# The gate and up products of the second feed-forward stage as seven half-size block products

## The chip, the cores and the metric

The kernel runs on one core of one Trainium2 chip. The metric is the device time of one launch in microseconds; the kernel before takes 2736.75 us (median of 3 runs, 2736.74 to 2738.9). All tensors are float32 in memory. A matrix product is made of three passes on TensorE, because each float32 operand is split into a high part (rounded to the engine's fp32r format) and a low part (what the rounding left out): high by high, high by low, low by high.

## The reference, cut to what matters

Two network blocks follow each other. The first has two feed-forward layers; the change is in the second of them:

```python
def swiglu(u, w13, w2):
    a, b = jnp.split(u @ w13, 2, axis=-1)
    return (jax.nn.silu(a) * b) @ w2

def half_ffn(h, shift, scale, gate, g_pre, g_post, w13, w2):
    u = modulate(rmsnorm(h, g_pre), shift, scale)
    return h + 0.5 * gate * rmsnorm(swiglu(u, w13, w2), g_post)
```

Here `u` has 512 tokens by 1024 features, `w13` is 1024 by 5632 (2816 gate columns, 2816 up columns) and `w2` is 2816 by 1024.

## The kernel before

All weights of the dense layers come in slots of 1 MB or less, in one order given by the table `STREAM`. A slot g has a parity p = g % 2, and with it one of two buffers `raw`, `whi`, `wlo` (128 partitions by 2048 float32) and a pair of PSUM banks. SyncE loads slot g when slot g-2 is split (`feed_sp`). GpSimd splits it (`feed_pool`): one multiply by one writes `whi` (L186), one subtraction writes `wlo` (L189), after the slot that used these buffers before has left TensorE. TensorE then runs 16 weight tiles by three passes (`three_pass`, L204 to L206). Four semaphores order this: `w_landed`, `w_hi`, `w_split`, `slot_done`, and a fifth, `acc_free`, says that PSUM banks were read.

`ffn` is the feed-forward stage. The hidden layer is done in two halves. Of each half, 11 slots `gu_b0` (or `gu_b1`) carry 128 gate and 128 up columns each, then 8 slots `dn_b0` (`dn_b1`) multiply by `w2`. In a gate and up slot TensorE makes gate and up, each 128 hidden features by 512 tokens, in the slot's two banks: 8 feature tiles by 3 passes by 2 outputs, 48 matmuls with 512 moving columns. Then ScalarE makes the silu of gate (L1271), VectorE multiplies it by up and frees the banks (L1306), ScalarE rounds the product (`hh`, L1277), and VectorE takes the low part (`hl`, L1312). These four run beside TensorE's next slot.

The stage begins with `JoinedNorm`, which makes `uh_b` and `ul_b`, the two parts of `u`, one 128-feature tile k after the other: three VectorE steps (L1062, L1073, L1082), two ScalarE steps (L1022, L1027), and VectorE's low part (L1066). TensorE's first slot follows it tile by tile. GpSimd has nothing to do in this time.

Of the kernel before, what the change touches and what calls it, by code (L numbers as in the profile page):

```python
# [149 lines left out]
def feed_ahead(e, b, more=0):  # L150

    upto = min(b + 1 + more, NSLOTS)
    pool, e.split_upto = (e.split_upto, upto), max(e.split_upto, upto)
    sp, e.loaded_upto = (e.loaded_upto, min(upto + 2, NSLOTS)), max(e.loaded_upto, min(upto + 2, NSLOTS))
    return sp, pool


def feed_sp(e, sp, span):

    tiles = {n: f for n, _, f in STREAM}

    def load(name, i, p, g, ihalf, ghalf):

        sp.wait_ge(e.w_split, g - 1)
        src = e.dram[name]
        sp.dma_start(e.raw[p][:, 0:tiles[name] * P],
                     src[i] if isinstance(i, int) else src[ds(i, 1)].rearrange("a p n -> p (a n)")  # L170
                     ).then_inc(e.w_landed[p], 16)

    slots(sp, *span, load)
# [755 lines left out]
class JoinedNorm:  # L929


    def __init__(self, e, name, sums, uh, ul, pre, g, ring_at, r1, r2, store=None, joint=True, third=None):
        self.e, self.st, self.sums, self.w, self.y, self.x = e, Stage(e, name), sums, sums.w, sums.y, sums.x
        self.uh, self.ul, self.pre, self.g, self.store, self.joint = uh, ul, pre, g, store, joint
        self.r1, self.r2, self.third = r1, r2, third
        w, sb, q = self.w, self.st.sb, self.w // NSTRIP
        self.R2, self.R1 = sb("r2s", [P, w], TMP), sb("r1s", [P, w], TMP + W * 4)
        self.sd1, self.inv1, self.a, self.b, self.c, self.d, self.sd2, self.inv2 = (
            sb(n, [P, q], TMP + 2 * W * 4 + m * W) for m, n in enumerate(
                ("sd1", "inv1", "a", "b", "c", "d", "sd2", "inv2")))  # L940
# [49 lines left out]
    def act(self, act):  # L990
# [25 lines left out]
            nc.scalar.activation(self.third[0][:, :], e.raw[r][:, :], ACT.Copy).then_inc(e.w_hi, 1)  # L1016
        for k in range(KT):
            act.wait_ge(self.t_ready, k + 1)
            if k >= 2:
                act.wait_ge(self.lo_ready, k - 1)  # L1020
            for c, s in parts_of(self.w):
                last = nc.scalar.activation(self.u[k % 2][:, c], self.t[k % 2][:, c], ACT.Identity,  # L1022
                                            scale=e.gs[:, self.pre, k, s:s + 1],
                                            bias=e.mods[:, 3 * self.pre * KT + k, s:s + 1])
            last.then_inc(self.u_ready, 1)
            act.wait_ge(self.u_ready, k + 1)
            nc.scalar.activation(self.uh[:, k, :], self.u[k % 2][:, :], ACT.Copy).then_inc(self.hi_ready, 1)  # L1027

    def dve(self, dve):
        e, V, q, done = self.e, self.e.nc.vector, self.w // NSTRIP, [0]  # L1030
# [32 lines left out]

        def lo(k):
            dve.wait_ge(self.hi_ready, k + 1)
            V.tensor_tensor(self.ul[:, k, :], self.u[k % 2][:, :], self.uh[:, k, :].bitcast(F32), ALU.subtract  # L1066
                            ).then_inc(self.lo_ready, 1)

        dve.wait_ge(self.r1_ready, 1)
# [102 lines left out]
def ffn(e, name, up, down, w, htiles, uh, ul, y, hid_at, front=None, late_load=None, cond=None, sums=None):  # L1172
# [3038 lines left out]
def program(nc, dram):  # L4211
# [31 lines left out]
    with one_block(e):  # L4243
# [20 lines left out]
        back_in.close()  # L4264
    uh, ul = at("uh_b", [P, KT, T], 0, F32R), at("ul_b", [P, KT, T], 16384, F32R)
    n3 = JoinedNorm(e, "n3", sums, uh, ul, 2, START["gu_b0"][0], MAIN + 123904, (e.bank[2 * (START["gu_b0"][0] % 2)],),
                    (e.bank[2 * (START["gu_b0"][0] % 2) + 1],), joint=False)
    Y2 = at("Y2", [P, KT, T], 107520)
    with one_block(e):
        post_sum = SquareSum(e, "s4", Y2, 6, sums.pick)  # L4270
        ffn(e, "fb", "gu_b", "dn_b", T, HTILES, uh, ul, Y2, MAIN + 32768, front=n3, sums=post_sum)
        xh, xl = at("xh", [P, KT, T], 0, F32R), at("xl", [P, KT, T], 16384, F32R)
        p3 = StripPost(e, "p3", post_sum, Y2, xh, xl, "gates2", (2, Y1), dram["h1"])
        QF, KF = at("QF", [P, DNH, T], 32768), at("KF", [P, DNH, T], 49152)
# [70 lines left out]
```

## Time and profile before

| | |
|---|---|
| median of 3 runs | 2736.75 us |
| span of the profiled execution | 2732.5 us |
| outside the span (median less span) | 4.25 us |
| TensorE matmul busy | 2583.3 us, 95% |
| GpSimd busy | 1322.8 us, 48% |
| VectorE busy | 1166.0 us, 43% |
| ScalarE busy | 757.4 us, 28% |

The page gives the busy time of each engine over the whole span. The stage in question lies between 1276 and 1652 us; its 22 gate and up slots run from 1280 to 1406 and from 1466 to 1586 us. A matmul's duration in the trace holds its way through the array, so that two that follow each other overlap; the step from one start to the next is what one costs.

### The profile page before, as it was taken

How to read it: one execution, taken by the hardware profiler on the slowest of the kernel's cores; microseconds unless marked ns; L12 is line 12 of the kernel's file. 1: busy time of each engine (PE TensorE's matmuls, PEld its weight loads, DVE VectorE, ACT ScalarE, POOL GpSimd, SP SyncE). 2: the span in 40 equal slices, each digit the busy share in tenths (PEclk: the TensorE clock that was granted, in tenths of full speed). 3: DMA queues.
4: the chain of work that ended last, by engine and by line, in shares of the span. 5: the costliest groups of instructions: out<-in, count | busy, mean ns of one | idle time of the engine just before them, and what ended most of it. 6: DMA issues, size and time to landing. Idle time of an engine off the chain costs nothing. (4 is left out here: it accounts for less than half of the span.)

```text
span 2732.5 us, 36022 instructions
## 1 busy us (share of the span) xinstructions
PE 2583.3 (95%) x14430; PEld 2204.8 (81%) x14430; DVE 1166.0 (43%) x1704; ACT 757.4 (28%) x1216; POOL 1322.8 (48%) x425
## 2 busy tenths in 40 slices
PE   7999999998999999998999998999989999969997
PEld 5888888887899788876888886878887898857775
DVE  5112101167764553026111215364435144359997
ACT  5111001135120432105100104334431012127774
POOL 1343455441563047673777775555427776610000
PEclk8999999999999999999999998999999999979999
DMA  7443121123321022232223224120012322539994
GB/s 296 185 185 144 65 77 61 62 97 118 111 77 64 1 96 77 77 142 78 92 79 113 87 84 192 64 76 1 1 63 93 124 93 93 185 130 395 374 373 172
DMA packets 52850, 334.60 MB, mean 122 GB/s; under 512 B 6660, under 2 KB 7684, under 8 KB 20016
## 3 DMA queue, kind: packets, MB, share of 16 engines
q1 hardware_dynamic: 51136, 327.02, 32.2%
q0 software_dynamic: 1584, 5.78, 0.5%
q8 instruction: 90, 1.47, 0.2%
q14 instruction: 40, 0.33, 0.0%
HBM read 314.41 MB, written 22.07 MB: 123 GB/s over the span
## 5 line engine op out<-in xcount | busy, mean ns | idle before, releaser
L186 POOL TENSOR_TENSOR whi<-raw,one_col 128x2048 fp32r<-128x2048 f32 (+2 forms) x155 | 515.8, 3328 | 857.9 <-PE bank L206 767.7
L189 POOL TENSOR_TENSOR wlo<-raw,whi 128x2048 fp32r<-128x2048 f32 (+2 forms) x155 | 676.7, 4366 | 12.1
L204 PE MATMUL bank<-uh_a,whi 128*128 128x512 f32 (+1 forms) x704 | 239.1, 340 | 0.0
L205 PE MATMUL bank<-ul_a,whi 128*128 128x512 f32 (+1 forms) x704 | 237.8, 338 | 0.0
L206 PE MATMUL bank<-uh_a,wlo 128*128 128x512 f32 (+1 forms) x704 | 237.5, 337 | 0.0
L3938 DVE TENSOR_TENSOR moe_wl<-moe_raw,moe_wh 128x2048 fp32r<-128x2048 f32 x84 | 189.4, 2282 | 7.2 <-DMA xs_scratch<-moe_tok,moe_dest 5.4
L3874 ACT ACTIVATE moe_wh<-moe_raw 128x2048 fp32r<-128x2048 f32 x84 | 159.8, 1912 | 25.6 <-PE bank L3849 19.7
L204 PEld LDWEIGHTS bank<-uh_a,whi 128*128 128x128 f32 x704 | 134.3, 191 | 18.3 <-issue 4.1
L204 PE MATMUL bank<-uh_b,whi 128*128 128x512 f32 x352 | 138.9, 394 | 8.1 <-DVE ul_b L1066 7.1
L206 PEld LDWEIGHTS bank<-uh_a,wlo 128*128 128x128 f32 x704 | 134.2, 191 | 14.3
L205 PEld LDWEIGHTS bank<-ul_a,whi 128*128 128x128 f32 x704 | 134.3, 191 | 14.0
L205 PE MATMUL bank<-ul_b,whi 128*128 128x512 f32 x352 | 137.9, 392 | 0.0
L206 PE MATMUL bank<-uh_b,wlo 128*128 128x512 f32 x352 | 137.9, 392 | 0.0
L3786 POOL DMA_INDIRECT out_dram<-moe_y,moe_rows x7 | 6.7, 951 | 264.0 <-DVE moe_y L3995 264.0
L1271 ACT ACTIVATE fa_sil<-bank 128x512 f32<-128x512 f32 x22 | 13.2, 599 | 395.7 <-PE bank L206 395.7
L204 PE MATMUL bank<-fa_hh,whi 128*128 128x512 f32 (+1 forms) x352 | 118.7, 337 | 1.0 <-DVE fa_hl L1312 1.0
L205 PE MATMUL bank<-fa_hl,whi 128*128 128x512 f32 (+1 forms) x352 | 118.4, 336 | 0.0
L206 PE MATMUL bank<-fa_hh,wlo 128*128 128x512 f32 (+1 forms) x352 | 118.3, 336 | 0.0
L204 PE MATMUL bank<-xh_r,whi 128*128 128x512 f32 x256 | 100.6, 393 | 5.9 <-POOL wlo L189 3.6
L206 PE MATMUL bank<-xh_r,wlo 128*128 128x512 f32 x256 | 99.7, 390 | 0.0
L205 PE MATMUL bank<-xl_r,whi 128*128 128x512 f32 x256 | 99.6, 389 | 0.0
L3821 PE MATMUL bank<-moe_wh,moe_xsh 128*128 128x512 f32 x224 | 90.9, 406 | 2.8 <-DVE moe_xsl L3944 2.8
(633 smaller groups left out, 6366.0 us busy)
## 6 DMA issues: line engine op xcount, KB each, us to landing
moe_raw<-moe_w_dram SPq DMA_DIRECT2D x84, 1024.0 KB, 7.4
cond_ring<-w_ada_dram SPq DMA_DIRECT2D x27, 1024.0 KB, 7.0
raw<-gu_a_dram SPq DMA_DIRECT2D x22, 1024.0 KB, 6.9
raw<-gu_b_dram SPq DMA_DIRECT2D x22, 1024.0 KB, 4.9
raw<-wqkv_dram SPq DMA_DIRECT2D x12, 1024.0 KB, 4.8
raw<-dn_a_dram SPq DMA_DIRECT2D x16, 704.0 KB, 4.1
raw<-dn_b_dram SPq DMA_DIRECT2D x16, 704.0 KB, 4.1
n_ada<-w_ada_dram SPq DMA_DIRECT2D x9, 1024.0 KB, 21.6
```

The costliest lines, as they stand in the source:

```text
L186: e.nc.gpsimd.tensor_tensor(e.whi[p][:, 0:f], e.raw[p][:, 0:f], e.one_col[:, 0:1].to_broadcast([P, f]), ALU.mult).then_inc(e.w_hi, 1)
L189: e.nc.gpsimd.tensor_tensor(e.wlo[p][:, 0:f], e.raw[p][:, 0:f], e.whi[p][:, 0:f].bitcast(F32), ALU.subtract).then_inc(e.w_split, 1)
L204: e.nc.tensor.matmul(out, wh, xh, start=first, stop=False)
L205: e.nc.tensor.matmul(out, wh, xl, start=False, stop=False)
L206: return e.nc.tensor.matmul(out, wl, xh, start=False, stop=last)
L1271: last = nc.scalar.activation(sil[p][:, 0:T], e.bank[2 * p][:, :], ACT.Silu)
L3786: nc.gpsimd.indirect_dma_start(out=e.dram["out"], out_offset=bass.IndirectOffsetOnAxis(ap=rows[r][:, :], axis=0), in_=Y[r][:, :], in_offse ...
L3821: nc.tensor.matmul(out, xsh[b % 2][:, k, :], w[:, cc], start=k == 0, stop=False)
L3874: nc.scalar.activation(wh[s % RING_W][:, :], raw[s % RING_RAW][:, :], ACT.Copy).then_inc(hi_done, 1)
L3938: nc.vector.tensor_tensor(wl[s % RING_W][:, :], raw[s % RING_RAW][:, :], wh[s % RING_W][:, :].bitcast(F32), ALU.subtract).then_inc(lo_done, 1)
```

## The change

Twenty of the 22 gate and up slots (all but the first two) no longer go through `pe_feature_major` but through the new class `Seven`; `ffn_seven` takes the place of `ffn` for this stage. Take one slot's weights as a 2 by 2 block matrix (gate or up; feature tiles 0 to 3 or 4 to 7), and the tokens as another (the same two halves of the features; tokens 0 to 255 or 256 to 511). A Strassen scheme (Winograd's form of it) makes the four output blocks from seven block products in place of eight. Each product is 4 weight tiles by 3 passes, 12 matmuls with 256 moving columns.

- **Weights.** GpSimd makes four sums and differences of weight blocks (128 by 512 each), `s[0]` to `s[3]`. Seven units (three raw blocks, four sums) are split into high and low parts: the high part always by ScalarE, the low part by VectorE for units 0 to 4 and by GpSimd for units 5 and 6. The units go through eight places in the old `whi` and `wlo` buffers (`lay_out`).
- **Tokens.** Four differences of token blocks (`t_raw`) are made by GpSimd while the norm runs, 16 operations of 128 by 256, which read the norm's `u`. That is now kept for all 8 tiles (`kept`) and no longer in two buffers. ScalarE and VectorE split them once.
- **Outputs.** Products 0 to 3 go to four half-wide regions in four banks, products 4 to 6 are added to three of them; VectorE mixes them by five additions of 128 by 256, three of which must be done before TensorE may add on.

The core of the diff, first the weights on GpSimd and the products on TensorE:

```diff
+    def pool_slot(self, pool, i):
+        ...
+        pool.wait_ge(e.w_landed[g % 2], 16 * (g // 2) + 16)
+        if i:
+            pool.wait_ge(self.lo_part, self.VECTOR * (i - 1) + 4)
+            pool.wait_ge(e.w_split, self.slot[i - 1] + 1)
+        G.tensor_tensor(s[0][:, :], a21, a22, ALU.add).then_inc(self.s_ready, 1)
+        pool.wait_ge(self.s_ready, 4 * i + 1)
+        G.tensor_tensor(s[1][:, :], s[0][:, :], a11, ALU.subtract).then_inc(self.s_ready, 1)
+        G.tensor_tensor(s[2][:, :], a11, a21, ALU.subtract).then_inc(self.s_ready, 1)
+        pool.wait_ge(self.s_ready, 4 * i + 3)
+        G.tensor_tensor(s[3][:, :], a12, s[1][:, :], ALU.subtract).then_inc(self.s_ready, 1)
+        pool.wait_ge(self.hi_part, 6 * i + 6)
+        self.low(G, i, 5).then_inc(self.lo_pool, 1)
+        pool.wait_ge(e.w_hi, g + 1)
+        pool.wait_ge(self.lo_part, self.VECTOR * (i + 1))
+        pool.wait_ge(self.lo_pool, i + 1)
+        self.low(G, i, 6).then_inc(e.w_split, 1)
+
+    def pe_slot(self, pe, g):
+        ...
+        for j, (out, first) in enumerate(((one, True), (six, True), (seven, True), (five, True),
+                                          (one, False), (seven, False), (five, False))):
+            if j < self.VECTOR:
+                pe.wait_ge(self.lo_part, self.VECTOR * i + j + 1)
+            elif j == 5:
+                pe.wait_ge(self.lo_pool, i + 1)
+            else:
+                pe.wait_ge(e.w_split, g + 1)
+            ...
+            if j >= 4:
+                pe.wait_ge(self.mixed, 5 * i + j - 3)
```

Then ScalarE and VectorE, which work on slot i's outputs and on slot i+1's units in one fixed order (`SUM` says which sum a unit is: unit 3 is `s[0]`, 1 is `s[1]`, 2 is `s[2]`, 6 is `s[3]`; units 0, 4 and 5 are raw blocks):

```diff
+    def act_slot(self, act, g, n, sil, v, hh, hi_ready, lo_ready, down=None):
+        ...
+        if more:
+            self.act_unit(act, i + 1, 0)
+        act.wait_ge(self.multiplied, 6 * i + 1)
+        act.wait_ge(lo_ready, n - 1)
+        e.nc.scalar.activation(v[:, self.h[0]], one, ACT.Copy).then_inc(self.copied, 1)
+        if more:
+            for j in range(1, 4):
+                self.act_unit(act, i + 1, j)
+        ...
+        act.wait_ge(self.multiplied, 6 * i + 5)
+        act.wait_ge(e.acc_free, g - 1)
+        silu(0, one)
+        if more:
+            self.act_unit(act, i + 1, 4)
+            self.act_unit(act, i + 1, 5)
+        act.wait_ge(self.mixed, 5 * i + 5)
+        silu(1, five)
+        if more:
+            self.act_unit(act, i + 1, 6)
+        act.wait_ge(e.acc_free, g + 1)
+        e.nc.scalar.activation(hh, v[:, :], ACT.Copy).then_inc(hi_ready, 1)
+
+    def dve_slot(self, dve, g, n, sil, v, hh, hl, hi_ready, lo_ready, down=None):
+        ...
+        for j, (out, a, b) in enumerate(((u, x0, six), (x1, u, seven), (x1, x1, five))):
+            if more:
+                self.dve_unit(dve, i + 1, j)
+            dve.wait_ge(self.multiplied, 6 * i + 2 + j)
+            if j:
+                dve.wait_ge(self.mixed, 5 * i + j)
+            else:
+                dve.wait_ge(self.copied, i + 1)
+            mix(out, a, b)
+        if more:
+            self.dve_unit(dve, i + 1, 3)
+            self.dve_unit(dve, i + 1, 4)
+        ...
+        dve.wait_ge(self.multiplied, 6 * i + 6)
+        mix(seven, u, seven)
+        dve.wait_ge(e.slot_done, g + 1)
+        mix(five, u, five)
+        dve.wait_ge(self.mixed, 5 * i + 4)
+        dve.wait_ge(self.silu_ready, 2 * i + 1)
+        V.tensor_tensor(x0, sil[:, self.h[0]], seven, ALU.mult)
+        dve.wait_ge(self.silu_ready, 2 * i + 2)
+        V.tensor_tensor(x1, sil[:, self.h[1]], x1, ALU.mult).then_inc(e.acc_free, 1)
+        dve.wait_ge(hi_ready, n + 1)
+        V.tensor_tensor(hl, v[:, :], hh.bitcast(F32), ALU.subtract).then_inc(lo_ready, 1)
```

The tokens' differences, which GpSimd makes during the norm (`tile_ready` is the norm's `u_ready`):

```diff
+    def pool_tokens(self, pool, tile_ready):
+        G, (h0, h1), u, t = self.e.nc.gpsimd, self.h, self.kept, self.t_raw
+        for k in range(HK):
+            pool.wait_ge(tile_ready, k + HK + 1)
+            G.tensor_tensor(t[0][:, k, :], u[:, k, h1], u[:, k, h0], ALU.subtract).then_inc(self.t_ready[0], 1)
+            G.tensor_tensor(t[2][:, k, :], u[:, k + HK, h1], u[:, k, h1], ALU.subtract).then_inc(self.t_ready[2], 1)
+            pool.wait_ge(self.t_ready[0], k + 1)
+            G.tensor_tensor(t[1][:, k, :], u[:, k + HK, h1], t[0][:, k, :], ALU.subtract).then_inc(self.t_ready[1], 1)
+            pool.wait_ge(self.t_ready[1], k + 1)
+            G.tensor_tensor(t[3][:, k, :], u[:, k + HK, h0], t[1][:, k, :], ALU.subtract).then_inc(self.t_ready[3], 1)
```

The rounding of unit 0 and the silu of slot i run on ScalarE ahead of what they precede in the list above, whatever is ready. In the last slot of a half the next down slot's weights take the place of the units (`act_down`). The loops over slots are written out and no longer run as loops of the engines' sequencers.

## Rows read from the trace of the kernel before

**Rows 1.** The page: busy shares, and the busy tenths in 40 slices.

```profile
PE 2583.3 (95%) x14430; PEld 2204.8 (81%) x14430; DVE 1166.0 (43%) x1704; ACT 757.4 (28%) x1216; POOL 1322.8 (48%) x425
PE   7999999998999999998999998999989999969997
PEclk8999999999999999999999998999999999979999
```

**Rows 2.** Busy us (count) of each engine by stretch, then TensorE's granted clock, DMA.

```profile
core 0: us, PE busy (x) PEld busy (x) DVE busy (x) ACT busy (x) POOL busy (x), PEclk, DMA share, GB/s
1275.00:1280.00 5.00, 0.06 (x1) 0.00 (x0) 4.97 (x10) 2.60 (x4) 0.00 (x0) 0.50 0.64 210
1280.40:1285.40 5.00, 5.00 (x12) 3.81 (x13) 5.00 (x10) 3.08 (x5) 0.00 (x0) 0.50 0.00 0
1290.40:1295.40 5.00, 3.97 (x17) 2.52 (x15) 4.02 (x7) 3.04 (x5) 0.00 (x0) 1.00 0.01 2
1297.40:1406.00 108.60, 108.60 (x480) 89.90 (x479) 18.64 (x20) 18.74 (x25) 83.25 (x20) 1.00 0.26 88
```

**Rows 3.** Timeline of TensorE: start, duration us; a gate and up slot, a 256-column product.

```profile
1300.15 0.39 PE L205 MATMUL bank<-ul_b,whi 128*128 128x512 f32 x1
1300.38 0.39 PE L206 MATMUL bank<-uh_b,wlo 128*128 128x512 f32 x1
...
2189.86 0.28 PE L246 MATMUL bank<-whi,xh_r 128*128 128x256 f32 x1
2189.98 0.28 PE L247 MATMUL bank<-wlo,xh_r 128*128 128x256 f32 x1
```

**Rows 4.** Durations (ns, min/median/max) of the nearest operations on GpSimd, VectorE and ScalarE.

```profile
L2603 POOL TENSOR_TENSOR delta_lm<-delta_n,LMASK x48: 1258/1270/1789, 1834.4 to 1998.5; 128x512 f32<-128x512 f32 x48
L1066 DVE TENSOR_TENSOR ul_b<-n_u,uh_b x8: 680/681/692, 1279.3 to 1294.9; 128x512 fp32r<-128x512 f32 x8
L1308 DVE TENSOR_TENSOR fa_v<-fa_sil,bank x22: 404/414/415, 64.9 to 544.4; 128x256 f32<-128x256 f32 x22
L1027 ACT ACTIVATE uh_b<-n_u x8: 629/631/635, 1278.5 to 1294.3; 128x512 fp32r<-128x512 f32 x8
L1273 ACT ACTIVATE fa_sil<-bank x22: 377/378/379, 63.8 to 543.4; 128x256 f32<-128x256 f32 x22
```

**Rows 5.** Timeline in the stage: VectorE's and GpSimd's steps beside each other.

```profile
1297.42 3.60 POOL L186 TENSOR_TENSOR whi<-raw,one_col 128x2048 fp32r<-128x2048 f32 x1 [34.74 <-PE bank L206]
1300.97 0.69 DVE L1312 TENSOR_TENSOR fb_hl<-fb_v,fb_hh 128x512 f32 x1 [0.92 <-ACT fb_hh L1277]
1301.10 5.02 POOL L189 TENSOR_TENSOR wlo<-raw,whi 128x2048 fp32r<-128x2048 f32 x1
1308.33 3.60 POOL L186 TENSOR_TENSOR whi<-raw,one_col 128x2048 fp32r<-128x2048 f32 x1 [2.20 <-PE bank L206]
1310.61 1.87 DVE L1312 TENSOR_TENSOR fb_hl<-fb_v,fb_hh 128x512 f32 x1 [0.93 <-ACT fb_hh L1277]
1312.01 4.93 POOL L189 TENSOR_TENSOR wlo<-raw,whi 128x2048 fp32r<-128x2048 f32 x1
```

**Rows 6.** GpSimd's low parts over the whole run: ns, min/median/max.

```profile
L189 POOL TENSOR_TENSOR wlo<-raw,whi x155: 2387/4607/5211, 64.3 to 2395.7; 128x2048 fp32r<-128x2048 f32 x117, 128x1408 fp32r<-128x1408 f32 x32, 128x1024 fp32r<-128x1024 f32 x6
```

**Rows 7.** Timeline: two VectorE operations in a row against two of GpSimd.

```profile
741.29 3.68 POOL L186 TENSOR_TENSOR whi<-raw,one_col 128x2048 fp32r<-128x2048 f32 x1 [2.43 <-PE bank L206]
741.55 8.71 DVE L1598 SCALAR_TENSOR_TENSOR proj_con<-proj_raw,params,proj_con 128x511 f32<-128x511 f32 x2
745.05 4.93 POOL L189 TENSOR_TENSOR wlo<-raw,whi 128x2048 fp32r<-128x2048 f32 x1
```

**Rows 8.** Timeline of the hand-over between engines at the last gate and up slot.

```profile
1406.83 0.69 DVE L1306 TENSOR_TENSOR fb_v<-fb_sil,bank 128x512 f32<-128x512 f32 x1 [8.38 <-ACT fb_sil L1271]
1407.55 0.63 ACT L1277 ACTIVATE fb_hh<-fb_v 128x512 fp32r<-128x512 f32 x1 [0.75 <-DVE fb_v L1306]
```

**Rows 9.** Timeline of VectorE in the norm, tile 4's step of the loop.

```profile
1287.15 0.68 DVE L1073 TENSOR_TENSOR Y<-n_z,XR 128x512 f32<-128x512 f32 x1
1287.75 0.68 DVE L1062 TENSOR_TENSOR n_z<-Y,n_r1s 128x512 f32<-128x512 f32 x1
1288.35 0.68 DVE L1082 TENSOR_TENSOR n_t<-Y,n_r2s 128x512 f32<-128x512 f32 x1
1288.96 0.68 DVE L1066 TENSOR_TENSOR ul_b<-n_u,uh_b 128x512 fp32r<-128x512 f32 x1
1289.56 0.68 DVE L1073 TENSOR_TENSOR Y<-n_z,XR 128x512 f32<-128x512 f32 x1
...
1294.92 0.69 DVE L1066 TENSOR_TENSOR ul_b<-n_u,uh_b 128x512 fp32r<-128x512 f32 x1 [0.95 <-ACT uh_b L1027]
```

**Rows 10.** Timeline of ScalarE in the norm: when tile 4 of u is there.

```profile
1286.66 0.81 ACT L1022 ACTIVATE n_u<-n_t,mods,gs 128x512 f32<-128x512 f32 x1 [0.93 <-DVE n_t L1082]
```

More of the change, by code:

```diff
@@ L929, with __init__ @@
 class JoinedNorm:
-    def __init__(self, e, name, sums, uh, ul, pre, g, ring_at, r1, r2, store=None, joint=True, third=None):
+    def __init__(self, e, name, sums, uh, ul, pre, g, ring_at, r1, r2, store=None, joint=True, third=None, kept=None):
         self.e, self.st, self.sums, self.w, self.y, self.x = e, Stage(e, name), sums, sums.w, sums.y, sums.x
@@ L942, in __init__ @@
                                   for i, n in enumerate("ztu"))
+        if kept is not None:
+            self.u = [kept[:, k, :] for k in range(KT)]
+        self.nu, self.kept = len(self.u), kept
         (self.chain, self.sd1_ready, self.inv1_ready, self.mean_ready, self.sd2_ready, self.inv2_ready, self.r1_psum,
@@ L1018, in act @@
             act.wait_ge(self.t_ready, k + 1)
-            if k >= 2:
-                act.wait_ge(self.lo_ready, k - 1)
+            if k >= self.nu:
+                act.wait_ge(self.lo_ready, k + 1 - self.nu)
             for c, s in parts_of(self.w):
-                last = nc.scalar.activation(self.u[k % 2][:, c], self.t[k % 2][:, c], ACT.Identity,
+                last = nc.scalar.activation(self.u[k % self.nu][:, c], self.t[k % 2][:, c], ACT.Identity,
                                             scale=e.gs[:, self.pre, k, s:s + 1],
@@ L1026, in act @@
             act.wait_ge(self.u_ready, k + 1)
-            nc.scalar.activation(self.uh[:, k, :], self.u[k % 2][:, :], ACT.Copy).then_inc(self.hi_ready, 1)
+            nc.scalar.activation(self.uh[:, k, :], self.u[k % self.nu][:, :], ACT.Copy).then_inc(self.hi_ready, 1)
     def dve(self, dve):
@@ L1065, in lo @@
             dve.wait_ge(self.hi_ready, k + 1)
-            V.tensor_tensor(self.ul[:, k, :], self.u[k % 2][:, :], self.uh[:, k, :].bitcast(F32), ALU.subtract
+            V.tensor_tensor(self.ul[:, k, :], self.u[k % self.nu][:, :], self.uh[:, k, :].bitcast(F32), ALU.subtract
                             ).then_inc(self.lo_ready, 1)
@@ L4266, in program @@
     n3 = JoinedNorm(e, "n3", sums, uh, ul, 2, START["gu_b0"][0], MAIN + 123904, (e.bank[2 * (START["gu_b0"][0] % 2)],),
-                    (e.bank[2 * (START["gu_b0"][0] % 2) + 1],), joint=False)
+                    (e.bank[2 * (START["gu_b0"][0] % 2) + 1],), joint=False, kept=at("kept_b", [P, KT, T], 36864))
+    seven = Seven(e, "sv", T, uh, ul, n3.kept, MAIN + 59392,
+                  {1: MAIN + 123904, 2: MAIN + 132096, 3: MAIN + 77824},
+                  (MAIN + 86016, MAIN + 88064, TMP + 14336, MAIN + 140288), TMP + 2048, START["gu_b0"][0],
+                  [(START["gu_b0"][0] + 2, START["gu_b0"][1]), START["gu_b1"]])
     Y2 = at("Y2", [P, KT, T], 107520)
@@ L4270, in program @@
         post_sum = SquareSum(e, "s4", Y2, 6, sums.pick)
-        ffn(e, "fb", "gu_b", "dn_b", T, HTILES, uh, ul, Y2, MAIN + 32768, front=n3, sums=post_sum)
+        ffn_seven(e, "fb", "gu_b", "dn_b", T, HTILES, uh, ul, Y2, MAIN + 32768, n3, post_sum, seven)
         xh, xl = at("xh", [P, KT, T], 0, F32R), at("xl", [P, KT, T], 16384, F32R)
```

251 lines of the change are left out of this document (added).

## The prediction

> **What bounds the kernel now.** I read the page first: TensorE is busy for 95% of the span, at full clock in nearly every slice, GpSimd for 48%, VectorE for 43% [rows 1]. Then the stage by stretches: over its first eleven gate and up slots TensorE never rests, while GpSimd works 83 of 109 us, VectorE and ScalarE 19 each [rows 2]. So here TensorE's column rate is the bound and fewer columns are worth having, if the other engines keep up. The timeline gives its price: 0.227 us from one 512-column matmul to the next, 0.120 us for 256 columns [rows 3]. A slot now is 48 x 0.2267 = 10.88 us.
>
> **TensorE's part of the change.** Seven products of 12 matmuls at 0.120 are 84 x 0.120 = 10.08 us, so 0.80 us less in a slot, 16 us in twenty. That is the most this change can give.
>
> By the Trainium skill ("TensorE: Matmul & The Clock Gate", section "Wait — 56ns, not 53.3ns?") a warm matmul costs its columns at 2.4 GHz and some 2.5 ns. By that, as an estimate, the slots would be 10.35 and 9.17 us and the gain 23 us. The rows above show a larger cost for each matmul, and the sum goes by them.
>
> **What the others have to do in a slot.** GpSimd: four sums and two low parts of 128x512 in place of two operations of 128x2048. The nearest row is 1.27 us [rows 4], so 7.6 us, and 0.08 more where a step waits for the one before (whi ends at 1301.02, wlo starts at 1301.10 [rows 5]). VectorE: five low parts and the hidden low part at 0.68; five mixes and two multiplies at 0.41. ScalarE: seven roundings and the hidden one at 0.63, one copy and two silus of 256 columns at 0.38, 6.2 us [rows 4]. A hand-over between engines costs some 0.04 us (VectorE ends at 1407.52, ScalarE starts at 1407.55 [rows 8]). Busy time alone would fit into 10.08 us.
>
> **Two engines that take turns.** A VectorE operation with two SBUF inputs stands still while GpSimd works [rows 5]: `hl` takes 0.69 us alone, but 1.87 when it comes into whi, and it ends at 1312.48, 0.55 after whi's end (1311.93). GpSimd stands still too: wlo takes 4.61 as a rule [rows 6], but 5.02 when it starts at 1301.10 beside an `hl` that ends at 1301.66, as though it had started 0.15 before that end. Who is next is seen where two of VectorE meet two of GpSimd [rows 7]: of two VectorE operations in a row the first gets in after whi, and the second waits out the whole wlo, which had asked meanwhile. So each turn of VectorE within GpSimd's work costs 0.55 - 0.15 = 0.40 us. Mixes read PSUM and one SBUF tile and I count no turn for them.
>
> Of this the Trainium skill ("SBUF — State Buffer", section "Who interferes with whom") says that the pair of ports is held for the whole of an instruction. Taken so, six turns of 1.27 and six of 0.68 would be 11.7 us a slot, an estimate, more than 10.88 already. The rows let them overlap by 0.28, and then it is 6 x (1.27 + 0.40) = 10.0 us, about 10.2 with the last multiply; I take the rows.
>
> **The loop that sets the pace.** The waits of the diff close a loop of one turn per slot: low part of unit 6 of slot i on GpSimd, then sums s0, s1, s2 of slot i+1, then ScalarE's unit 2, VectorE's low part of it, and only then, because VectorE's list has them in this order, the mix that TensorE's product 6 of slot i waits for; after product 6 the last mix, silu, ScalarE's unit 6, GpSimd's low part of unit 6 of slot i+1. I lay it out from t = 0, the end of low 6 of slot i.
> - `hl` of slot i-1 has been asked for during low 6 and ends at 0.55. s0 starts in effect at 0.40, ends 1.67. Low 0 (asked meanwhile) ends 2.22; s1 in effect from 2.07, ends 3.34; mix 0 at 2.67. s2 ends 4.61.
> - ScalarE's unit 1 (3.38 to 4.01); VectorE's low 1 is asked in the middle of s2, ends 5.16; mix 1 5.61. s3 in effect from 5.01, ends 6.28. Unit 2 is rounded at 5.28, but low 2 is asked during s3, ends 6.83; mix 2 7.28.
> - TensorE: product 4 from 2.7, product 5 from 5.65, product 6 from 7.33 to 8.77, and 0.16 more until the last matmul is out (0.28 long at a step of 0.12 [rows 3]).
> - ScalarE: unit 3 5.93, silu 6.35, unit 4 7.00, unit 5 7.67. GpSimd asks for low 5 at 7.71, while low 3 runs on VectorE, and is next [rows 7]: 9.10. Low 4 9.65, mix 3 10.10, mix 4 10.45, silu 10.87, unit 6 11.54, low 6 12.85.
> So 12.85 us. TensorE waits 2.8 of them, before products 4, 5 and 6. In the ten slots after which `lay_out` skips a place, unit 5 also waits for product 5; low 4 then comes first and low 5 beside the mixes, and the turn closes at 11.78. With the turns left out altogether the same loop is 10.4 us: 3.9 for the sums, 1.4 and 0.4 for unit, low part and mix, 1.6 for the product, 2.5 from mix to low 6, and 0.5 for product 5 ahead of it and hand-overs.
>
> **The sum.** The half stages have 9 and 11 such slots.
> - 16 middle slots, eight of each kind: 8 x 12.85 + 8 x 11.78 = 197.0 against 16 x 10.88 = 174.1, +22.9. Bounds: 10.4 each, -7.7; 12.85 each, +31.5.
> - Two last slots, with no next units in the way: 10.08 each, -1.6.
> - First slot of the first half. Its units 4 to 6 have places only when the slot before is done, and ScalarE does a token rounding (1024 columns, some 1.1 us), silu and `hh` first: units 4, 5, 6 at 4.4, 5.1, 5.8 after the slot's start, low 6 at 7.7, against 3.1 or so in the middle of the run. Then 8.8 us to the end of product 6: 16.5, +5.6. Bounds: +4 with no turns, +8.
> - First slot of the second half: low 6 at 4.0, 12.8 in all, +1.9 (0 to +3).
> - The norm. TensorE's first slot follows VectorE tile by tile, four operations at a step of 0.60 us [rows 9], and GpSimd was idle. Now tile 4 of u, ready at 1287.47 [rows 10], sets off four GpSimd operations, and each later tile four more. One of 256 columns would be near 0.70 (1.27 less 256 columns at the 2.2 ns between the 512- and the 1024-column form, 2.39 at its shortest [rows 4, 6]). In turns, a VectorE operation costs 1.12 in place of 0.60. From 1287.5 to 1295.6 VectorE has 13 of them, and GpSimd 12 before the last: 12 x 0.52 = +6.2. Bounds: 0, if they slip between; +7.
> - Clock. After 5 us in which TensorE stood still (the stretch to 1280) its clock is granted at 0.50, the 1.2 GHz level, for the stretch from 1280.4; with 1.03 us idle of 5, from 1290.4, it is at 1.00 [rows 2]. Slower tiles in the norm and the waits in the first slot may cost such a stretch; I take +2 (0 to +5).
> - Nothing else moves: the down slots keep their weights' path, the loads have their raw buffer at low 6 and need some 5 us of 12, and ScalarE's table load at every second slot (not on the path now) goes.
> Sum: 22.9 - 1.6 + 5.6 + 1.9 + 6.2 + 2 = +37.0. Whether low 4 or low 5 goes first is decided by 0.1 us; if it is always low 4, 8.6 less. I take 35: the span 2732.5 becomes 2767.5, and with the 4.2 around it the time 2771.7.
>
> **The rivals.**
> - Turns that cost nothing on the path (GpSimd's and VectorE's work falls into each other's gaps). For: busy time fits. Against: in the layout every low part is asked for within a GpSimd operation. Then the loop is 10.4: -7.7 - 1.6 + 4 + 0.4 + 0 = -5, 2732: no change.
> - TensorE stays the bound, not slower: the loop closes below 10.08, for which the sums of slot i+1 would have to run ahead of low 6 of slot i. From 10.08 on it decides. -16 with some +3 for the first slot, 2724. Against: the wait for `w_split` of the slot before stands ahead of s0, and raw has only two buffers.
> - The clock. If waits of 2.8 us in 12.8 were enough for the 1.2 GHz level, a 256-column matmul would step 0.21 us and a slot be 18 us or more, +145 in all, near 2880. For: the clock after the pause before 1280 [rows 2]. Against: from 1290.4 it holds 1.00 with 1 us idle in 5, about this share. Partly so, it is some 20 us above the forecast.
> - The change does not bring fewer columns: excluded by the count, 84 x 256 against 48 x 512.
>
> **How the numbers follow.** Forecast 0.77, free turns 0.11, TensorE-bound 0.07, clock 0.05. The range runs from 2744, where half of the turns and of the norm's delay are hidden, to 2792, where every slot is 12.85, both starts are at their upper bounds, the norm +7 and the clock +5. A measurement of this kernel can tell 0.2%, 5.5 us, from no change. Faster 0.09, same 0.09, slower 0.82.
>
> **What would show it.** TensorE: matmuls of 256 columns at 0.12, and idle time of 1 to 3 us a slot ahead of products 4 to 6, put down to VectorE's mixes, not to GpSimd's unit 6. VectorE's low parts at 1.1 to 1.8 us in place of 0.68, GpSimd's sums up to 1.6. Slots of 11.8 and 12.9 us, the last of each half 10.1. The first slot follows the norm 6 us later. I am wrong if low parts stay at 0.7, if slots are 10.1 to 10.5, or if products 0 to 3 are the ones that wait.

## The result and the profile after

| | before | after |
|---|---|---|
| median, us | 2737.5 (2736.74 to 2738.9) | 2771.88 (2768.38 to 2773.29) |
| span of the profiled execution, us | 2732.5 | 2766.5 |

Both medians are of four runs. The changed kernel is slower: ratio 1.0124, 95% interval 1.0112 to 1.0136. The forecast was 2771.7. It fits almost to the digit, and that is better than its working deserves: two terms were wrong in opposite directions.

The 4.2 us that the forecast added around the span was luck too. It is a median less the span of one execution. Each execution on record has some 1.9 us outside its own span (the profiled one of the kernel after: 2768.38 against 2766.5), so the rest of the 4.2 is scatter between executions, and the execution whose trace is read below took 3.3 us less than the forecast.

The page of the kernel after, against [rows 1]:

```profile
PE 2580.2 (93%) x15150; PEld 2233.1 (81%) x15150; DVE 1328.2 (48%) x1930; ACT 843.1 (30%) x1398; POOL 1335.5 (48%) x517
PE   7999999998999999997899898999989999969997
PEclk8999999999998999999999998999999999989999
```

TensorE has 720 more matmuls and yet 3.1 us less busy time, but two points less share: it now spends waiting what the columns gave back, and more. The windows of the stage show where, against [rows 2] (columns as there):

```profile
core 0: us, PE busy (x) PEld busy (x) DVE busy (x) ACT busy (x) POOL busy (x), PEclk, DMA share, GB/s
1292.30:1297.30 5.00, 3.02 (x12) 1.85 (x12) 4.71 (x7) 3.13 (x5) 5.00 (x3) 1.00 0.01 2
1315.00:1320.00 5.00, 4.71 (x27) 4.75 (x28) 4.77 (x6) 2.40 (x5) 1.28 (x1) 0.66 0.00 0
1325.00:1330.00 5.00, 0.98 (x8) 0.81 (x7) 1.92 (x3) 1.99 (x5) 4.84 (x4) 0.96 0.59 210
1330.00:1335.00 5.00, 5.00 (x32) 5.00 (x32) 3.52 (x7) 1.46 (x4) 1.57 (x2) 0.70 0.01 3
1334.00:1428.00 94.00, 83.63 (x668) 80.66 (x667) 73.50 (x100) 41.61 (x83) 64.38 (x44) 1.00 0.24 83
```

In the last row, eight seven-product slots at full clock, TensorE is idle for 10.4 of 94 us, where it never rested before. VectorE is "busy" for 73.5, but much of that is standing still inside an instruction. From the starts of the first matmuls of the slots:

| step of TensorE, us | before | after | predicted |
|---|---|---|---|
| wait before the first seven-product slot | 0 | 4.46 | 0 |
| first slot of the first half | 10.88 | 18.79 | 16.5 |
| middle slots, first half | 10.88 | 11.82 x4, 12.49 x3 | 11.78, 12.85 |
| first slot of the second half | 10.88 | 12.77 | 12.8 |
| middle slots, second half | 10.88 | 11.82 x6, 12.49 x3 | 11.78, 12.85 |
| last slot of each half | 10.88 | 10.08 | 10.08 |

TensorE's timeline over one long middle slot, start and duration: the last matmul of product 3 and the first of 4, then the last of 4 and the first of 5, the last of 5 and the first of 6.

```profile
1387.00 0.28 PE L1522 MATMUL bank<-uh_b,wlo 128*128 128x256 f32 x1
1387.72 0.36 PE L1519 MATMUL bank<-uh_b,whi 128*128 128x256 f32 x1 [0.44 <-DVE sv_u L1571]
...
1389.10 0.28 PE L1522 MATMUL bank<-uh_b,wlo 128*128 128x256 f32 x1
1390.65 0.36 PE L1519 MATMUL bank<-sv_t3h,whi 128*128 128x256 f32 x1 [1.27 <-DVE fb_v L1571]
...
1392.04 0.28 PE L1522 MATMUL bank<-sv_t3h,wlo 128*128 128x256 f32 x1
1392.35 0.36 PE L1519 MATMUL bank<-uh_b,whi 128*128 128x256 f32 x1
```

Beyond the step of 0.12 these are waits of 0.60, 1.43 and 0.19 us, 2.2 in all; a short slot lacks the first. The bracket names the releaser: VectorE's mixes (L1571). And the two engines beside each other in the same slot, against [rows 5] (L1491 is the sum s3, L1473 on GpSimd low 5; on VectorE L1473 low 1, 2, 3 and 4, L1571 the mixes):

```profile
1389.71 1.62 POOL L1491 TENSOR_TENSOR sv_s<-raw,sv_s 128x512 f32<-128x512 f32 x1
1392.20 1.76 POOL L1473 TENSOR_TENSOR wlo<-raw,whi 128x512 fp32r<-128x512 f32 x1 [0.88 <-ACT whi L1470]
...
1389.08 1.09 DVE L1473 TENSOR_TENSOR wlo<-sv_s,whi 128x512 fp32r<-128x512 f32 x1 [1.51 <-ACT whi L1470]
1390.10 0.41 DVE L1571 TENSOR_TENSOR fb_v<-sv_u,bank 128x256 f32<-128x256 f32 x1
1390.43 1.44 DVE L1473 TENSOR_TENSOR wlo<-sv_s,whi 128x512 fp32r<-128x512 f32 x1
1391.79 0.41 DVE L1571 TENSOR_TENSOR fb_v<-fb_v,bank 128x256 f32<-128x256 f32 x1
1392.12 0.68 DVE L1473 TENSOR_TENSOR wlo<-sv_s,whi 128x512 fp32r<-128x512 f32 x1
1392.73 1.78 DVE L1473 TENSOR_TENSOR wlo<-raw,whi 128x512 fp32r<-128x512 f32 x1
```

Low 5 was asked for at 1392.20, inside low 3, and ran to 1393.96; low 4, next on VectorE, ended at 1394.51, 0.55 later, though alone it takes 0.68. The mix at 1390.10 keeps its 0.41 inside the sum that runs from 1389.71 to 1391.33. This is the picture that the prediction drew from [rows 5] and [rows 7].

### The profile page after: what moved, and what is told of

It reads as the page before. It is cut to its first block and busy times, and to the rows that moved or that the text cites. A ratio compares the mean times of both kernels' runs of the same rounds, so it can differ in the third digit from the quotient of the medians.

```text
span 2766.5 us, 38062 instructions
## 1 busy us (share of the span) xinstructions
PE 2580.2 (93%) x15150; PEld 2233.1 (81%) x15150; DVE 1328.2 (48%) x1930; ACT 843.1 (30%) x1398; POOL 1335.5 (48%) x517
## 5 line engine op out<-in xcount | busy, mean ns | idle before, releaser
L186 POOL TENSOR_TENSOR whi<-raw,one_col 128x2048 fp32r<-128x2048 f32 (+2 forms) x133 | 438.9, 3300 | 784.8 <-PE bank L206 680.0
L189 POOL TENSOR_TENSOR wlo<-raw,whi 128x2048 fp32r<-128x2048 f32 (+2 forms) x133 | 570.5, 4290 | 10.4
L205 PEld LDWEIGHTS bank<-ul_a,whi 128*128 128x128 f32 x704 | 134.3, 191 | 13.8
L1519 PE MATMUL bank<-uh_b,whi 128*128 128x256 f32 x320 | 92.9, 290 | 8.6 <-DVE wlo L1473 4.3
L1521 PE MATMUL bank<-ul_b,whi 128*128 128x256 f32 x320 | 91.0, 284 | 0.0
L1522 PE MATMUL bank<-uh_b,wlo 128*128 128x256 f32 x320 | 91.0, 284 | 0.0
```

What stands on the lines that cost most here:

```text
L186: e.nc.gpsimd.tensor_tensor(e.whi[p][:, 0:f], e.raw[p][:, 0:f], e.one_col[:, 0:1].to_broadcast([P, f]), ALU.mult).then_inc(e.w_hi, 1)
L189: e.nc.gpsimd.tensor_tensor(e.wlo[p][:, 0:f], e.raw[p][:, 0:f], e.whi[p][:, 0:f].bitcast(F32), ALU.subtract).then_inc(e.w_split, 1)
L205: e.nc.tensor.matmul(out, wh, xl, start=False, stop=False)
L1519: e.nc.tensor.matmul(out, wh[:, col], xh[:, k, :], start=first and k == 0, stop=False, skip_group_check=not first)
L1521: e.nc.tensor.matmul(out, wh[:, col], xl[:, k, :], start=False, stop=False, skip_group_check=not first)
L1522: last = e.nc.tensor.matmul(out, wl[:, col], xh[:, k, :], start=False, stop=k == HK - 1, skip_group_check=not first)
```

## Experiments

My theory: the turns between VectorE and GpSimd close a loop longer than TensorE's 10.08 us. Rivals: the chain of waits alone (without turns) is too long; or it is one link of it (the order on VectorE, the order on GpSimd, the load). Each kernel below is the changed one with the edit shown.

### e5: GpSimd's work without its turns

Each of GpSimd's six operations of a slot becomes two fills of the same tile, which last nearly as long and read nothing. Order and waits stay; the sums and the low parts of units 5 and 6 are not computed.

```diff
-        G.tensor_tensor(s[0][:, :], a21, a22, ALU.add).then_inc(self.s_ready, 1)
+        fill(s[0][:, :]).then_inc(self.s_ready, 1)
```

> The order of the changed kernel, but each of GpSimd's six operations in a slot is replaced by two fills of the same 128x512 tile, which read nothing from SBUF (so the sums and two low parts are left out). Theory: with no reads on GpSimd's side VectorE's low parts all take 0.68 us, none 1.1 to 1.8. The loop without turns is 10.4 us with operations of 1.27 us; each tenth by which a pair of fills is shorter takes 0.4 off, down to TensorE's 10.1. So slots of 10.1 to 10.5, 2742 us (2735 to 2750). Rival C (the turns cost nothing that matters; order alone makes the loop 11.8 to 12.5): low parts shorter but slots above 11.

Measured: 2730.01 us against 2737.28, ratio 0.9973 (0.996 to 0.9986). All sixteen middle slots take 10.08 us, as expected. The total is below the expected 2735 to 2750, because the start became shorter too: the wait ahead of the first seven-product slot is 1.2 us in place of 4.46, that slot takes 14.76 in place of 18.79, and the first slot of the second half 11.07 in place of 12.77. The timeline of a middle slot, two of VectorE's low parts with a mix between, and two of GpSimd's fills:

```profile
1391.03 0.69 DVE L1474 TENSOR_TENSOR wlo<-sv_s,whi 128x512 fp32r<-128x512 f32 x1 [2.02 <-ACT whi L1471]
1391.64 0.42 DVE L1580 TENSOR_TENSOR fb_v<-sv_u,bank 128x256 f32<-128x256 f32 x1
1392.09 0.69 DVE L1474 TENSOR_TENSOR wlo<-sv_s,whi 128x512 fp32r<-128x512 f32 x1
...
1391.44 0.53 POOL L1484 MEMSET sv_s<- 128x512 f32 x1
1392.03 0.53 POOL L1487 MEMSET sv_s<- 128x512 f32 x1
```

Low parts last 0.69 beside busy fills, not 1.1 to 1.8, and TensorE does not wait. A pair of fills takes 1.11 us against 1.29 for an operation alone, so six of them are 1.1 us shorter; that is part of what this run took away, and cannot be told from the turns by this run alone. But of 11.82 and 12.49 the slots fell by 1.7 and 2.4 us to TensorE's own floor, more than these 1.1, and the low parts show the rest. So the chain of waits without turns is short enough, and the turns carry it over the floor.

### e1 and e2: one order at a time

e1 puts each of the first three mixes ahead of the low part that stood before it in VectorE's list. e2 puts the next slot's first three sums ahead of low 6 in GpSimd's.

```diff
         for j, (out, a, b) in enumerate(((u, x0, six), (x1, u, seven), (x1, x1, five))):
-            if more:
-                self.dve_unit(dve, i + 1, j)
             ...
             mix(out, a, b)
+            if more:
+                self.dve_unit(dve, i + 1, j)
```

```diff
         self.low(G, i, 5).then_inc(self.lo_pool, 1)
+        if g + 1 < b:
+            self.pool_sums(pool, i + 1)
         ...
         self.low(G, i, 6).then_inc(e.w_split, 1)
```

> VectorE's list is changed: each mix stands ahead of the low part of the next slot's unit that it stood behind. Theory (the loop that GpSimd's sums, ScalarE's units and VectorE's list close, with turns between GpSimd and VectorE): product 5 no longer waits and product 6 hardly, but the rest of the loop stays (sums, units 1 to 5, low parts, last mixes, silu, unit 6, low 6). Laid out as in the prediction it is 11.2 us in place of 11.8 and 12.5, so 2757 us (2750 to 2762). Rival A (the two engines' port turns alone fill some 12 us of a slot, whatever the order): slots stay at 11.8 and 12.5, 2772 us. Rival B (only the place of the mixes matters): slots at TensorE's own 10.1, 2740 us.

Measured: 2768.43 against 2737.28, ratio 1.0113 (1.0096 to 1.013): 3 us, not 15. All middle slots are 12.15 to 12.17. VectorE's timeline says why:

```profile
1376.60 0.41 DVE L1571 TENSOR_TENSOR fb_v<-sv_u,bank 128x256 f32<-128x256 f32 x1
1378.52 1.09 DVE L1473 TENSOR_TENSOR wlo<-sv_s,whi 128x512 fp32r<-128x512 f32 x1 [1.51 <-ACT whi L1470]
1379.54 0.41 DVE L1571 TENSOR_TENSOR fb_v<-fb_v,bank 128x256 f32<-128x256 f32 x1
```

Mix 1 now runs early, but mix 2 stands behind low 1, which waits for s1. The wait only went from product 5 to product 6, and the time is outside the expected 2750 to 2762. It is near rival A's 2772, but e2, with the same operations, speaks against its reason.

> GpSimd makes the first three sums of slot i+1 ahead of low 6 of slot i, and not behind it; everything else is as in the changed kernel. Theory: the loop is cut, because the sums no longer wait for the last mix, silu and unit 6 of the slot before. Same work, same turns of the port: slots of 10.1 to 10.6 us, near TensorE's own 10.08, and the stall of the very first slot before product 5 goes too: 2743 us (2737 to 2750). Rival A (port turns fill the slot): GpSimd and VectorE have exactly the same operations, so slots stay near 12 and the time near 2772.

Measured: 2757.59, ratio 1.0072 (1.0055 to 1.0089): a gain of 14 us where 29 were expected. Eleven of the sixteen middle slots are 11.0 to 11.2; three take 12.8 to 13.8, and two 10.3 and 10.4. GpSimd's timeline, and the issue of the load:

```profile
1388.74 1.79 POOL L1473 TENSOR_TENSOR wlo<-raw,whi 128x512 fp32r<-128x512 f32 x1 [0.84 <-ACT whi L1470]
1391.21 1.29 POOL L1486 TENSOR_TENSOR sv_s<-raw 128x512 f32<-128x512 f32 x1 [0.67 <-DMA raw<-gu_b_dram]
...
1386.38 0.33 SPq L169 DMA_DIRECT2D raw<-gu_b_dram  x1
```

The sums wait for the load, which is issued when low 6 of the slot before is done and lands 4.8 us later. Low 6, load, three sums, low 6: read from the timeline, a loop of 11.1 us that the old order had hidden; e6 tests it.

### e3 and e6: both orders, then the load

e3 is e1 and e2 together. e6 adds this: the load waits for what really reads `raw` last, low 4 and low 5, since low 6 reads a sum.

```diff
-                sp.wait_ge(e.w_split, g - 1)
+                sp.wait_ge(seven.lo_pool, i + 1)
+                sp.wait_ge(seven.lo_part, seven.VECTOR * (i + 1))
```

> Both reorderings together. Theory: TensorE is the bound, slots of 10.1 to 10.4 us, 2740 us (2734 to 2748), the same as with the sums alone or up to 4 us less. Rival A: near 2772.

Measured: 2755.51, ratio 1.0071 (1.0055 to 1.0088), and not 2734 to 2748. Most slots are 11.0 to 11.4, the others up to 13.4: the load's loop again, and e1's order adds 2 us at most while it holds.

> Both reorderings, and the load of slot g+2 no longer waits for low 6 of slot g (which doesn't read the raw buffer) but for low 4 and low 5. Theory: in the two kernels with early sums the loop of 11.1 us is low 6, load (4.9 us), three sums, low 6, and it opens: slots of 10.1 to 10.6 us, 2742 us (2736 to 2750). Rival A (what was left at 11.1 is the port's turns, 6 x 1.27 and seven turns of 0.40 with gaps): slots stay at 11.1, 2755 us.

Measured: 2742.59 against 2734.77, ratio 1.003 (1.0017 to 1.0042), as expected; the slots are 10.66, just above the 10.1 to 10.6 that I had given. What is left in a slot is low 3, then s0:

```profile
1382.21 3.14 DVE L1473 TENSOR_TENSOR wlo<-sv_s,whi 128x512 fp32r<-128x512 f32 x2
1385.28 0.68 DVE L1473 TENSOR_TENSOR wlo<-raw,whi 128x512 fp32r<-128x512 f32 x1
...
1383.06 1.75 POOL L1473 TENSOR_TENSOR wlo<-raw,whi 128x512 fp32r<-128x512 f32 x1
1385.49 1.62 POOL L1486 TENSOR_TENSOR sv_s<-raw 128x512 f32<-128x512 f32 x1 [0.68 <-DVE wlo L1473]
```

Low 3 (the second of the pair) waits out low 5, and s0, which overwrites what low 3 reads, waits for low 3: 0.68 us of GpSimd idle in each slot.

### e10: the sums in another order

If s0 takes that 0.68 us, let another sum go first: unit 2's, whose old value is read earlier.

```diff
-    SUM = {3: 0, 1: 1, 2: 2, 6: 3}
+    SUM = {2: 0, 3: 1, 1: 2, 6: 3}
```

> The kernel with both reorderings and the early load, and GpSimd makes its three early sums in the order unit 2, unit 3, unit 1. In that kernel's trace the first sum stands 0.6 us until VectorE's low 3 has read the tile that it writes; now the first sum needs only low 2 of the slot before. Theory: the last loop but TensorE's own is this one, so slots go from 10.66 to 10.1 to 10.4 us, 2738 us (2733 to 2741). Rival A (10.66 is what the port's turns need): slots stay, 2742.6 us.

Measured: 2749.45 against 2737.15, ratio 1.005 (1.0036 to 1.0064). Slots are 11.0, longer than in e6, so neither the theory (2733 to 2741) nor the rival (10.66) has it. The same place in the timeline:

```profile
1385.50 1.79 POOL L1473 TENSOR_TENSOR wlo<-raw,whi 128x512 fp32r<-128x512 f32 x1 [0.84 <-ACT whi L1470]
1387.26 1.74 POOL L1486 TENSOR_TENSOR sv_s<-raw 128x512 f32<-128x512 f32 x1
...
1387.77 1.78 DVE L1473 TENSOR_TENSOR wlo<-raw,whi 128x512 fp32r<-128x512 f32 x1
```

GpSimd no longer idles: its first sum starts right behind low 5. But now low 4, 0.68 in e6, meets that sum and takes 1.78, and mixes 3 and 4 stand behind it. In e6 the idle 0.68 us had let low 4 through. That this meeting is what made the slot longer is read from the timeline, and no run tests it by itself.

### e7, e11, e12: the start

All three have three plain slots in place of two, so that the first seven-product slot has 10.9 us more for its units. In e7 (on e6) GpSimd splits the third slot's weights, as it does the others; in e11 (on e10) and e12 (on e6, so with the old order of sums) ScalarE and VectorE do.

```diff
             up_slot(u0 + 1)
+            up_slot(u0 + 2)
-            for g in range(u0 + 2, u0_end):
+            for g in range(u0 + 3, u0_end):
                 seven.pe_slot(pe, g)
```

> As the kernel with the early load, but the third slot of the first half stays a plain one of 48 matmuls (19 slots of seven products in place of 20), so that the token differences, their splits and the first units have 10.9 us more, and so does the second slot's. Theory of the start (TensorE's first seven-product slot is late because GpSimd makes the tokens and the sums only after the norm, and has its low 6 late): the wait of 4.5 us before its product 0 and the 4 us inside it go, for 0.5 us lost by one slot less: 2734 us (2728 to 2742). Rival (the start costs the same wherever it is): 2742.

Measured: 2745.09 against 2734.77, ratio 1.0038 (1.0024 to 1.0053): no gain over e6. TensorE's waits from 1300 to 1345, longest first (total, times, longest):

```profile
PE bank L204 <- POOL wlo L189: 7.0, 1, 7.0
PE bank L1531 <- POOL wlo L1473: 2.0, 1, 2.0
```

The third plain slot itself waited 7.0 us: its split stands behind the sixteen token operations on GpSimd's queue. The wait of the first seven-product slot was not removed but moved one slot ahead, as the rival had it, and the time is above the expected 2728 to 2742.

> The same with a third plain slot in the first half, whose weights ScalarE and VectorE split while GpSimd makes the token differences. In the kernel with three plain slots TensorE stood still for 7.1 us ahead of the third, because its split was queued on GpSimd behind the tokens. Theory: the start costs what GpSimd has queued there, so this wait goes, and with it most of the start's 8 to 9 us: 2731 us (2726 to 2737), up to 0.3% under the kernel before. Rival (the time is lost at the first slot of seven products anyway, since low 6 comes late): 2737 us or more, as the kernel with two plain slots.

Measured: 2742.55 against 2737.15, ratio 1.0022 (1.0011 to 1.0032). No wait stands before the third plain slot nor before the first of seven products, which takes 14.3 us; in e10 it takes 16.9, behind a wait of 4.4. The total is 7 us less than e10's, which is the difference between the two forecasts; both are too low, by what the slots of 11.0 cost.

> This is the kernel with the third plain slot split by ScalarE and VectorE, with the sums back in the order unit 3, 1, 2. If the start and the pace of the middle slots are independent terms, the 16 middle slots go from 11.02 back to 10.66 us, 5.8 us less than 2742.5: 2736.8, the kernel before within 0.2%. The rival: the alignment of the turns depends on how the run starts, slots stay near 11.0, and the time near 2742.

Measured: 2736.03 against 2736.72, ratio 0.9997 (0.9988 to 1.0006). The two terms add as expected: slots of 10.66 and the good start. This version is equal to the kernel before within what can be measured.

### e13: five operations on GpSimd

e12 with `VECTOR = 6`: VectorE makes the low part of unit 5, and the load waits for the fourth sum where it waited for GpSimd's low 5.

```diff
-        pool.wait_ge(self.hi_part, 6 * i + 6)
-        self.low(G, i, 5).then_inc(self.lo_pool, 1)
```

> The same, and the low part of unit 5 is made by VectorE, behind that of unit 4, so that GpSimd has five operations in a slot and not six. Theory (turns close the loop): the sums of the next slot no longer stand behind GpSimd's low 5 and its turn with low 3, low 6 and the sums have 1.27 + 0.40 us more room, and the middle slots fall from 10.66 to some 10.1 to 10.3 us: 2727 to 2731, faster than the kernel before by 0.2 to 0.35%. Rival: VectorE's list is the bound (one more low part ahead of mix 3 holds the last mix, the silu and unit 6 back), slots stay at 10.6 or more: 2736 or above.

Measured: 2737.43, ratio 0.9997 (0.9988 to 1.0006); slots are 10.86, not 10.1 to 10.3. The rival has it, though at another place than I wrote. GpSimd's row and VectorE's:

```profile
1366.94 1.62 POOL L1486 TENSOR_TENSOR sv_s<-raw 128x512 f32<-128x512 f32 x1 [3.15 <-DVE wlo L1473]
...
1370.22 1.57 DVE L1610 TENSOR_TENSOR fb_v<-fb_sil,fb_v 128x256 f32<-128x256 f32 x1
1372.49 1.01 DVE L1612 TENSOR_TENSOR fb_hl<-fb_v,fb_hh 128x512 fp32r<-128x512 f32 x1 [0.70 <-ACT fb_hh L1566]
1373.42 0.41 DVE L1580 TENSOR_TENSOR sv_u<-fb_v,bank 128x256 f32<-128x256 f32 x1
```

GpSimd now idles 3.15 us a slot, and the sums still wait for low 3. The second multiply, 0.43 in e12, comes into a sum by 0.01 us and takes 1.57; hh, hl, mix 0 and the low parts up to low 3 follow, and TensorE waits 0.46 us before product 4. One turn fewer, and another operation caught. (e12 and e13 reach the total of before by different ways: shorter slots in one, a first slot of 11.95 us instead of 13.71 in the other.)

### e8 and e9: the norm

In the norm the predicted +6.2 us did not come. e8 breaks VectorE's row: from tile 4 on a fill of one column stands ahead of each operation of the norm. e9 makes GpSimd's first operation wide (one more of 512 columns ahead of the tokens), to see whether its width was the reason.

```diff
+        def breathe(k):
+            if not self.joint and k >= 4:
+                V.memset(self.sd1[:, breaks[0]:breaks[0] + 1], 0.0)
         def z(k):
+            breathe(k)
```

> The changed kernel, with a fill of one column on VectorE ahead of each operation of the norm from tile 4 on, so that its row of operations has breaks. Theory (GpSimd gets its turn only at a break in VectorE's row): GpSimd's first token difference takes 1.4 us or less in place of 5.7, VectorE's operations of the last tiles take 1.1 in place of 0.68, and the norm ends some 5 us later than in the changed kernel, beside 1 us for the fills themselves. Rival (GpSimd's first operation takes 5.7 us for a reason of its own, such as its first use): it still takes 5.7.

> The changed kernel with one more GpSimd operation, a difference of 512 columns, ahead of the token differences, asked for at the same moment of the norm. Theory (only a break counts, not the width): it takes 5.7 to 6.3 us, until VectorE's row breaks before 1295, as the operation of 256 columns did. Rival (a narrow operation is put last, a wide one would get its turn): at most 1.9 us, and VectorE's operations beside it at 1.8.

First the kernel after, in which GpSimd's first token operation was asked for at 1289.67:

```profile
1289.67 5.69 POOL L1445 TENSOR_TENSOR sv_t_raw<-kept_b 128x256 f32<-128x256 f32 x1 [24.89 <-ACT kept_b L1025]
...
1294.08 0.68 DVE L1076 TENSOR_TENSOR Y<-n_z,XR 128x512 f32<-128x512 f32 x1
1294.80 1.11 DVE L1085 TENSOR_TENSOR n_t<-Y,n_r2s 128x512 f32<-128x512 f32 x1
1295.83 1.21 DVE L1069 TENSOR_TENSOR ul_b<-kept_b,uh_b 128x512 fp32r<-128x512 f32 x1
```

Then e8, and e9:

```profile
1291.06 0.89 POOL L1456 TENSOR_TENSOR sv_t_raw<-kept_b 128x256 f32<-128x256 f32 x1 [24.91 <-ACT kept_b L1025]
1291.91 1.17 POOL L1457 TENSOR_TENSOR sv_t_raw<-kept_b 128x256 f32<-128x256 f32 x1
...
1292.43 1.20 DVE L1096 TENSOR_TENSOR n_t<-Y,n_r2s 128x512 f32<-128x512 f32 x1
```

```profile
1289.86 6.25 POOL L1445 TENSOR_TENSOR sv_t_raw<-kept_b 128x512 f32<-128x512 f32 x1 [24.87 <-ACT kept_b L1025]
1294.98 1.67 DVE L1085 TENSOR_TENSOR n_t<-Y,n_r2s 128x512 f32<-128x512 f32 x1
```

Measured (one run each, 2771.08 and 2771.3 us). In the kernel after GpSimd's operation lasted 5.69 us, where one like it takes 0.73 alone, while VectorE ran on at its 0.60 step with 0.68 each; it got in at VectorE's first break, 1294.76 to 1294.80. In e9 the operation of twice the width lasted 6.25, and it was held off for as long, some 5.0 us, so width is not it. In e8, with breaks, the operation was over after 0.89 us, and the two then took turns at a step of 1.13 us, the 1.12 of the prediction. The norm, from its first z to its last low part, became 4.3 us longer than in the kernel after. So the prediction's price of a turn was right, and its assumption that turns would be taken was wrong. That e8's total is unchanged shows that this delay is not a price of its own here: TensorE's first down slot starts 150.6 us after the norm's first operation, against 151.8 in the kernel after, since the time was taken out of the wait that followed.

## Why the prediction was right, and where it was not

By the same trace, against its own span:

| term, us | predicted | measured |
|---|---|---|
| norm | +6.2 | +0.5 |
| first seven-product slot with the wait before it | +5.6 | +12.4 |
| clock | +2 | in the line above |
| middle slots, 16 | +22.9 | +19.0 |
| first slot of the second half | +1.9 | +1.9 |
| two last slots | -1.6 | -1.6 |
| wait before the second half's first slot | 0 | -1.2 |
| sum | +37.0, taken as +35 | +31.0 |

The stage as a whole, from its first matmul to the first of the next stage, became 31.1 us longer (1280.15 to 1655.70 before, 1282.26 to 1688.87 after). The other 2.9 of the span's 34.0 are outside it, 2.1 of them ahead of the norm, where nothing was changed. In the profiles of the variants the norm starts -2.3 to +3.9 us from where it did before, so I take it as scatter between executions; its cause stays open.

**The bound and TensorE's part** were right: 256-column matmuls at a step of 0.12, and 10.08 us in each slot with nothing in the way.

**The turns** were right in mechanism and price. Low 4 ended 0.55 us after GpSimd's operation; low parts took 1.1 to 1.8, sums up to 1.6. TensorE waited for mixes, before products 4, 5 and 6. e5 shows that without turns all of it is gone in the middle slots. Of this the Trainium skill ("SBUF — State Buffer", section "Who interferes with whom") calls the shared ports an exclusive lock. The trace agrees that one stands still while the other works, but for some 0.28 us at each hand-over (0.68 less the 0.40 of a turn), and there the measurement decides. Its limit, that a GpSimd operation must read SBUF to be in the way, agrees with e5, where fills left the low parts at 0.69.

**The middle slots** were 3.9 us too high, a mis-sized term. The long kind takes 12.49, not 12.85; the short kind 11.82, not 11.78. And I counted eight of each where there are six long and ten short. The kind is made in one slot and shows in the next: where low 5 goes ahead of low 4 (1379.72 and 1380.24), low 6 starts late (1383.70), the next slot's `hl` and low 0 meet it and the sum behind it, and mix 0 holds product 4 for 0.60 us, at 1387.72. The last long one of each half thus falls on the last slot, which has no units to make and did not wait. With the right count and my sizes the term would have been 20.8.

**The norm** was the step that failed. I let each of GpSimd's operations take its turn; it could not get in at all until VectorE paused, and caught only the last two (e8, e9).

**The first slot** failed the other way. Low 6 ended 9.3 us after the slot's start, not at 7.7 as laid out: units 4 to 6 were some 1 us late, because `hh` ahead of them waited for VectorE's queue, and low 6 itself took 1.51. The larger error is what comes before the slot, which I had not laid out: three token low parts of 1024 columns on VectorE and three sums on GpSimd, taking turns. The timeline of the kernel after:

```profile
1308.96 2.31 DVE L1459 TENSOR_TENSOR sv_t1l<-sv_t_raw,sv_t1h 128x1024 fp32r<-128x1024 f32 x1
1311.19 2.28 DVE L1459 TENSOR_TENSOR sv_t3l<-sv_t_raw,sv_t3h 128x1024 fp32r<-128x1024 f32 x1
1313.40 1.74 DVE L1473 TENSOR_TENSOR wlo<-raw,whi 128x512 fp32r<-128x512 f32 x1
...
1315.29 0.36 PE L1519 MATMUL bank<-uh_b,whi 128*128 128x256 f32 x1 [4.30 <-DVE wlo L1473]
```

Such a token low part takes 1.21 us alone, 2.3 here. Product 0 waits 4.46 us for low 0 behind them: a queue that I had given no cost. Most of it is turns as well: in e5, with fills in place of the sums, the same two low parts take 1.21 and the wait is 1.2 us. Within the slot TensorE waits 1.3 and 4.2 us, and the clock costs 3.2 more (18.79 less 10.08, 1.34, 4.18; I had +2). After the wait of 4.46 and after that of 4.2 it is granted at 0.66 and 0.70 over the next 5 us: for a part of them at the 1.2 GHz level, where these matmuls step 0.213 us, and then at 2.4 GHz again, with 0.120. In the middle slots, with waits of up to 1.5 us, it stays at 1.00, as I had read from [rows 2], so the clock's rival fell.

The GpSimd tokens that I moved from the norm are in part what fills this queue, so the norm's and the start's errors hang together, and it is no accident that they nearly cancel: e8 made the norm 4.3 us longer, TensorE's wait for low 0 was gone, and the total did not move. That was not in my reasoning, however; I had them as two independent terms. With the turns that I had assumed, as e8 forces them, the two terms are near what I gave: the norm +4.8 for +6.2, the first slot with its wait and the clock +6.9 for +7.6.

**The range.** Its ends do not come out of the conditions given for them. Half of the turns and of the norm's delay gives about 2754, not 2744, and all the upper bounds give about 2790, not 2792. The measured time lies inside either way.

**The rivals.** Free turns gives 2732; it is nearly what e5 measures (2730), and it fell because the turns are there. The TensorE-bound slot asked for sums ahead of low 6. e2, e3 and e6 show that this order alone isn't enough: the load, low 3 and the alignment of turns come next, at 11.1, 11.0 and 10.66 us.

## What to carry to other kernels

Work that is moved from a saturated TensorE to VectorE and GpSimd must be costed as turns that the two engines take, not as busy shares: here both engines had half their time free and the change still lost 1.2%. When a loop over several engines sets the pace, removing one wait mostly shows the next (mix, load, low 3, multiply), and often worth less than its own length. Before filling an idle engine, ask whom its idleness lets through.

## What the hardware showed that I had not expected

In the norm VectorE held GpSimd off for as long as its operations followed each other without a break: some 5.0 us of the 5.69 and of the 6.25, through nine operations, the one that ran at the request included, until a pause of some 0.04 us let it in. With a one-column fill ahead of each operation GpSimd got in after the one that was running. The Trainium skill's section named above says that whoever holds the ports holds them for one instruction; that they can pass from one VectorE instruction to the next while GpSimd waits is what these runs add. Yet in the middle slots low 5 gets in between low 3 and low 4, which also follow each other unbroken, and so did wlo in [rows 7]. What decides between the two stays open: no run here separates the age of the request, the length of the row or the kinds of operands.
